# Five modulation tiles multiplied on ScalarE, and four reorderings, in a two-block transformer kernel

### What is the reference?

```python
c_act = silu(c)
mods = split(c_act @ w_ada + b_ada, 9)             # 72 tiles of 128 columns
h = rms_norm(x, g_ffn1) * (1 + sc1) + sh1
x = x + 0.5 * gt1 * swiglu(h, w1_gu, w1_down)      # FFN 1, then mixer and FFN 2
...
x = x + token_mixer(rmsnorm(x), ...)               # 4 HGRN heads, 4 mLSTM heads
x = x + cross_attention(rmsnorm(x), rmsnorm(mem), w_xq, w_xkv, w_xo)
x = x + square(relu(rmsnorm(x) @ w_up)) @ w_down
return rmsnorm(x)
# an mLSTM head: h = (scores @ v) / max(|den|, ...), forward and backward in time,
# then a norm over the head (square, mean, power -0.5), times a sigmoid gate
```

### Which lines change?

- Two more slots for modulation tiles (laid over the gate and operand buffers), and five of the eleven tiles of VectorE multiplied by ScalarE, 128 columns at a time, in place; VectorE still folds them.
- In the HGRN groups, TensorE's two items a unit stand one chunk later in most units; five of VectorE's final residual pieces move with them.
- The last mLSTM blocks: VectorE's first and last decay multiplies of head 3 stand ahead of other work, ScalarE takes the value work of a unit ahead of the decay exponentials, TensorE turns the previous head back after the last pair instead of ahead of it, and ScalarE does a dummy Ln ahead of the last head.
- The last four modulation tiles of the first FFN's last part are taken every second unit instead of in the first four.

```diff
-PE_TILES, HEAD_SLOTS = (0, 1, 2, 5, 8), 6
+PE_TILES, HEAD_SLOTS = (0, 1, 2, 5, 8), 8
+ACT_TILES = DVE_TILES[4:9]
...
+            def tile_scale(a):
+                w = head_tile[a % HEAD_SLOTS]
+                act.wait_ge(tile_landed[a % HEAD_SLOTS], 16 * (a // HEAD_SLOTS + 1))
+                for c in range(DC):
+                    ws = slice(c * P, (c + 1) * P)
+                    ins = nc.scalar.activation(w[:, ws], w[:, ws], ACT.Copy, scale=cact[:, c:c + 1])
+                ins.then_inc(tile_scaled, 1)
...
             for c in range(DC):
-                split(V_XK + c + 2)
+                if c > 1:
+                    split(V_XK + c + 2)
+                if DVE_TILES[c + 3] in ACT_TILES:
+                    tile_scale(DVE_TILES[c + 3])
...
             for c in range(DC):
                 kv_evac(V_XK + c, xk[:, c, :])
-                tile_mul(DVE_TILES[c + 2])
-                split(V_XK + c + 2)
-                tile_fold(DVE_TILES[c + 2])
+                if c == 0:
+                    tile_mul(DVE_TILES[3])
+                    tile_fold(DVE_TILES[3])
+                elif 1 < c < 7:
+                    tile_fold(DVE_TILES[c + 2])
+                elif c == 7:
+                    tile_mul(DVE_TILES[10])
+                if c > 0:
+                    split(V_XK + c + 2)
+                if c == 6:
+                    tile_mul(DVE_TILES[9])
+                if c > 5:
+                    tile_fold(DVE_TILES[c + 3])
...
-                        if f == 0 and 2 <= c < 2 + ADA_TAIL:
-                            ada(ADA_PART[part + 1] - ADA_TAIL + c - 2)
+                        if f == 0 and tail_tile(part, c, 2) is not None:
+                            ada(tail_tile(part, c, 2))
...
-                    unit_part(v, H, 0, 2)
+                    c0, c1 = {0: (2, 6), 4: (3, 6)}.get(sl, (3, 7))
+                    unit_part(v, H, 0, c0)
                     if sl == 0 and h > 0:
                         hg_values(h - 1)
                     hg_item(h, 2 * sl)
                     group_turn(v - 1)
-                    unit_part(v, H, 2, 6)
+                    unit_part(v, H, c0, c1)
...
-                    unit_part(v, H, 6, DC)
+                    unit_part(v, H, c1, DC)
...
-            turn_back(2)
             pair(3, 3)
-            unit_part(V_WO2, G, 0, 3, first=(op_ready, J_Y2))
+            unit_part(V_WO2, G, 0, 2, first=(op_ready, J_Y2))
+            turn_back(2)
+            unit_part(V_WO2, G, 2, 3, first=(op_ready, J_Y2))
...
             after_unit(U + 15)
             head_hi(NH2 + 2)
+            nc.scalar.activation(ln_ready[:], eps_col[:], ACT.Ln)
             forward(3)
...
+            decayed(3, 0)
+            both(2)
             split_next(U + 15)
-            both(2)
             operand_lo(J_Y2 + NH2 + 1, NH2 + 1)
-            decayed(3, 0)
             decayed(3, 1)
             decayed(3, 2)
             after_unit(U + 15)
+            decayed(3, 3)
             ml_out(2)
-            decayed(3, 3)
```

More of the change, by code:

```diff
@@ L68, with folded @@
 ADA_PART = (16, 36, 56, 72)
-PE_TILES, HEAD_SLOTS = (0, 1, 2, 5, 8), 6
+PE_TILES, HEAD_SLOTS = (0, 1, 2, 5, 8), 8
 DVE_TILES = [a for a in range(16) if a not in PE_TILES]
+ACT_TILES = DVE_TILES[4:9]
+def folded(a):
+    return 3 * DVE_TILES.index(a) + 3 - sum(t <= a for t in ACT_TILES)
 PART_LEN = 44
@@ L81, in raw_of @@
     base, k, gu = V_FFN1 + PART_LEN * part, v - V_FFN1 - 24 * part, 2 * FF_PARTS[part]
+    if part == 2 and k >= gu:
+        return base + gu + k + (k - gu + 1) // 2
     return base + 2 * k if k < gu + ADA_TAIL else base + gu + ADA_TAIL + k
@@ L86, in raw_of_ada, with tail_tile @@
     part = sum(a >= start for start in ADA_PART[1:])
-    return V_FFN1 + PART_LEN * part + 2 * (a - ADA_PART[part]) + 1
+    base, k, gu = V_FFN1 + PART_LEN * part, a - ADA_PART[part], 2 * FF_PARTS[part]
+    return base + 2 * gu + 3 * (k - gu) + 1 if part == 2 and k >= gu else base + 2 * k + 1
+def tail_tile(part, c, shift=0):
+    k = c - shift
+    if part == 2:
+        k = ADA_TAIL - 1 if shift and c == DC - 1 else k // 2 if k % 2 == 0 else -1
+    return ADA_PART[part + 1] - ADA_TAIL + k if 0 <= k < ADA_TAIL else None
 def step_of(a):
@@ L158, in build @@
         eps2_col = sb("eps2_col", [P, 1])
+        ln_ready = sb("ln_ready", [P, 1])
         stat = sb("stat", [P, 2, 6, 4])
@@ L165, in build @@
         normed = [sb(f"normed{i}", [P, S]) for i in range(2)]
-        gate_in = [sb(f"gate_in{i}", [P, S]) for i in range(2)]
-        opnd = [sb(f"opnd{i}", [P, S]) for i in range(2)]
+        gated_in = sb("gated_in", [P, 4 * S])
+        gate_in = [gated_in[:, i * S:(i + 1) * S] for i in range(2)]
+        opnd = [gated_in[:, (2 + i) * S:(3 + i) * S] for i in range(2)]
         WORK = 16100
@@ L239, in build @@
         head_tile = [work[:, i:i + D] for i in (0, 12 * S, 14 * S, 18 * S + 4, 20 * S + 4, 22 * S + 4)]
+        head_tile += [gated_in[:, i:i + D] for i in (0, 2 * S)]
         ident = con[:, CON["ident"]:CON["ident"] + P]
@@ L268, in build @@
         evac = [sem(f"evac{i}") for i in range(2)]
-        ada_step, tile_step = sem("ada_step"), sem("tile_step")
+        ada_step, tile_step, tile_scaled = sem("ada_step"), sem("tile_step"), sem("tile_scaled")
         tile_landed = [sem(f"tile_landed{i}") for i in range(HEAD_SLOTS)]
@@ L441, in _ @@
                     load_at(u, u if kc == DC else c, kc)
-                    if c < ADA_TAIL:
-                        load_at(u + 1, u + 1 if kc == DC else u0 + 4 * kc + c)
+                    if tail_tile(part, c) is not None:
+                        load_at(u + 1, u + 1 if kc == DC else u0 + 4 * kc + c // 2)
             def run(v0, v1, w0, kc=DC):
@@ L653, in _ @@
             split(V_XK + 1)
+            def tile_scale(a):
[5 more added lines that the diff above has]
+                ins.then_inc(tile_scaled, 1)
+            split(V_XK + 2)
             stats(N_MEM)
+            split(V_XK + 3)
             for c in range(DC):
-                split(V_XK + c + 2)
+                if c > 1:
+                    split(V_XK + c + 2)
+                if DVE_TILES[c + 3] in ACT_TILES:
+                    tile_scale(DVE_TILES[c + 3])
                 if c < DC // 2:
@@ L996, in _ @@
             decays(3, 0, 1)
-            after_unit(U + 14)
             forward(2)
-            decays(3, 1, 2)
+            group_unit(U + 14)
+            split_next(U + 15)
             group_values(U + 14)
-            decays(3, 2, NB)
+            decays(3, 1, NB)
             token_norm(2)
@@ L1221, in swiglu @@
                                 ALU.mult, ALU.mult).then_inc(fsq_done, 1)
-                        if f == 0 and c < ADA_TAIL:
-                            ada(ADA_PART[part + 1] - ADA_TAIL + c)
+                        if f == 0 and tail_tile(part, c) is not None:
+                            ada(tail_tile(part, c))
                     if f == 0:
@@ L1268, in tile_fold @@
                     n = D >> (k + 1)
-                    dve.wait_ge(tile_step, 3 * DVE_TILES.index(a) + k + 1)
+                    if k == 0 and a in ACT_TILES:
+                        dve.wait_ge(tile_scaled, ACT_TILES.index(a) + 1)
+                    else:
+                        dve.wait_ge(tile_step, folded(a) - 2 + k)
                     nc.vector.tensor_tensor(w[:, 0:n], w[:, 0:n], w[:, n:2 * n], ALU.add).then_inc(tile_step, 1)
@@ L1280, in _ @@
                 tile_fold(a)
+            split(V_XK + 2)
+            tile_mul(DVE_TILES[2])
+            tile_fold(DVE_TILES[2])
             dve.wait_ge(rstd_done, N_MEM + 1)
@@ L1296, in _ @@
                 kv_evac(V_XV + c, x_vT[c % 2])
-                if c == 0:
-                    tile_mul(DVE_TILES[10])
                 if c < 2:
                     split(V_XV + c + 2)
-                if c == 0:
-                    tile_fold(DVE_TILES[10])
                 if c == 1:
@@ L1693, in _ @@
                     unit_evac(v)
-                    if 5 * h + sl < DC:
-                        x_final(5 * h + sl)
+                    if h < 2 and sl > 0:
+                        x_final(4 * h + sl - 1)
             U = V_ML
@@ L1963, in tile_sum @@
             def tile_sum(a):
-                pe.wait_ge(tile_step, 3 * DVE_TILES.index(a) + 3)
+                pe.wait_ge(tile_step, folded(a))
                 w = head_tile[a % HEAD_SLOTS]
@@ L1997, in _ @@
             for c in range(DC):
-                unit(V_XV + c, M, n=MEM)
-                for a in {0: (13,), 1: (14, 15)}.get(c, ()):
-                    modulation(a)
+                if c == 1:
+                    unit_part(V_XV + 1, M, 0, 4, n=MEM)
+                    modulation(15)
+                    unit_part(V_XV + 1, M, 4, DC, n=MEM)
+                else:
+                    unit(V_XV + c, M, n=MEM)
+                if c == 0:
+                    modulation(13)
+                    modulation(14)
                 if c > 0:
@@ L2297, in _ @@
             values_over(1, 1)
+            pair(1, 2)
```

(9 more changed lines are left out.)

### Where does the old version spend its time?

One profiled execution on the slowest core, in us unless ns is written; L12 is line 12 of the kernel. 1 busy time (PEld: TensorE's weight loads), 2 busy tenths in 40 slices (PEclk: granted clock), 3 DMA queues, 4 the chain that ended last, 5 costly groups with the idle time before them and its releaser, 6 DMA issues.

```text
span 2232.5 us, 27086 instructions
## 1 busy us (share of the span) xinstructions
PE 2184.5 (98%) x10104; PEld 1772.0 (79%) x10104; DVE 1233.3 (55%) x1987; ACT 824.3 (37%) x1247; POOL 93.7 (4%) x73
## 2 busy tenths in 40 slices
PE   8999999999999999999999999999998999999998
PEld 7988888877777778878888887888776778888886
DVE  7886776764666434443333355566765454343443
ACT  4522222242333343342222235344576344232333
POOL 2000000010000000010000021000001001000001
PEclk9999999999999999999999999999999999999999
DMA  8654454532222222323333332112232212323322
GB/s 311 217 192 165 162 180 158 177 104 79 75 67 76 76 75 91 98 76 94 97 100 97 95 93 87 40 55 61 72 85 95 76 52 90 103 91 99 96 92 76
DMA packets 65497, 235.79 MB, mean 106 GB/s; under 512 B 7208, under 2 KB 9384, under 8 KB 64624
## 3 DMA queue, kind: packets, MB, share of 16 engines
q1 hardware_dynamic: 61344, 220.90, 30.5%
q0 software_dynamic: 1872, 11.36, 1.5%
q10 hardware_dynamic: 2176, 2.10, 0.3%
HBM read 230.12 MB, written 4.21 MB: 105 GB/s over the span
## 4 chain that ended last, share of the span: by engine, by line
PE 89%; DVE 6%; ACT 3%; issue 1%; DMA 1%; SPq 0%; ACTq 0%; DVEq 0%
PE bank L1859 24%; PE bank L1861 23%; PE bank L1860 23%; PE bank L1896 2%; PE bank L1898 2%; PE bank L1897 2%; PE bank L2180 2%; PE bank L2040 1%; PE bank L2065 1%; DVE wlo L1086 1%; DVE work L1095 1%; DMA raw<-w 1%; PE bank L2051 1%; PE bank L2195 1%; ACT whi L538 1%
## 5 line engine op out<-in xcount | busy, mean ns | idle before, releaser
L1859 PE MATMUL bank<-hhi,whi 128*128 128x512 f32 x1504 | 597.3, 397 | 1.4 <-DVE wlo L1086 1.3
L1086 DVE TENSOR_TENSOR wlo<-raw,whi 128x1024 fp32r<-128x1024 f32 (+1 forms) x353 | 428.8, 1215 | 288.0 <-ACT whi L538 285.3
L1861 PE MATMUL bank<-hhi,wlo 128*128 128x512 f32 x1504 | 586.6, 390 | 0.0
L1860 PE MATMUL bank<-hlo,whi 128*128 128x512 f32 x1504 | 586.3, 390 | 0.0
L538 ACT ACTIVATE whi<-raw 128x1024 fp32r<-128x1024 f32 (+1 forms) x353 | 368.3, 1043 | 478.0 <-PE bank L1861 415.9
L1859 PE MATMUL bank<-ghi,whi 128*128 128x512 f32 (+1 forms) x944 | 362.1, 384 | 10.1 <-DVE wlo L1086 6.5
L1860 PE MATMUL bank<-glo,whi 128*128 128x512 f32 (+1 forms) x944 | 357.9, 379 | 0.0
L1861 PE MATMUL bank<-ghi,wlo 128*128 128x512 f32 (+1 forms) x944 | 357.9, 379 | 0.0
L1859 PEld LDWEIGHTS bank<-hhi,whi 128*128 128x128 f32 x1504 | 282.5, 188 | 70.2 <-issue 9.1
L1861 PEld LDWEIGHTS bank<-hhi,wlo 128*128 128x128 f32 x1504 | 282.3, 188 | 59.7
L1860 PEld LDWEIGHTS bank<-hlo,whi 128*128 128x128 f32 x1504 | 282.6, 188 | 59.1 <-issue 2.6
(11 more groups left out here) (280 smaller groups left out, 2020.7 us busy)
## 6 DMA issues: line engine op xcount, KB each, us to landing
raw<-w SPq DMA_DIRECT2D x393, 512.0 KB, 3.6
work<-w SPq DMA_DIRECT2D x16, 512.0 KB, 6.8
raw<-w SPq DMA_DIRECT2D x16, 384.0 KB, 3.2
xT<-x_t POOLq DMA_DIRECT2D x1, 2048.0 KB, 9.0
kv_hbm<-work POOLq DMA_DIRECT2D x2, 1024.0 KB, 5.3
work<-rows_hbm POOLq DMA_DIRECT2D x4, 512.0 KB, 5.5
work<-kv_hbm POOLq DMA_DIRECT2D x2, 1024.0 KB, 6.4
y_t<-xT ACTq DMA_DIRECT2D x8, 256.0 KB, 3.0
```

What stands on the lines that cost most here:

```text
L1086: nc.vector.tensor_tensor(wlo[v % 2][:, 0:kc * P], raw[u % 4][:, 0:kc * P], whi[v % 2][:, 0:kc * P].bitcast(F32), ALU.subtract).then_inc(w ...
L1859: nc.tensor.matmul(dst, wh[:, ws], hi[:, c, :], start=c == 0, stop=False)
L1860: nc.tensor.matmul(dst, wh[:, ws], lo[:, c, :], start=False, stop=False)
L1861: ins = nc.tensor.matmul(dst, wl[:, ws], hi[:, c, :], start=False, stop=c == kc - 1)
```

### How long did it take before?

| | us |
|---|---|
| median of 3 runs (2231.91 to 2235.0) | 2234.76 |
| the profiled execution, its span | 2234.3, 2232.5 |
| busy PE, DVE, ACT | 2184.5 (98%), 1233.3 (55%), 824.3 (37%) |
| share of the chain of waits: PE, DVE, ACT | 89%, 6%, 3% |
| PE in 0 to 250 us, waits for a tile transfer | 6.2, once |
| PE in 0 to 250 us, waits for DVE's low part of an operand | 3.6, once |

### What did the forecast say?

The prediction took TensorE, 98% busy, to bound the kernel, so only gaps could be won: 3 (head) + 2.4 (HGRN) + 3.4 (mLSTM end) = 8.8 us, giving 2226.0 us, 0.4% faster, range 2219.0 to 2232.5 us.

### Faster or slower?

New time over old: 0.9974, so close to no change.

The change makes the kernel faster, by a quarter to a third of a per cent.

| | runs | median us | kernel before beside it | ratio, 95% interval |
|---|---|---|---|---|
| whole change, first measurement | 6 | 2227.53 | 2232.11 (6 runs) | 0.9974 [0.9964, 0.9984] |
| whole change, second measurement | 8 | 2225.39 | 2232.08 (13 runs) | 0.9968 [0.9957, 0.9979] |

A forecast was written before the change was run, and what follows sets the result against it.

The forecast's parts named there:

- HGRN, forecast 2.4 us: HGRN heads: one more chunk of own work covers TensorE's 0.83 us wait once a head, three heads, about 2.4 us.
- Head, forecast 3 us: Head: five multiplies, 5.7 us, leave VectorE for ScalarE; half of that, about 3 us, reaches TensorE.
- two more slots: Head: they should start earlier the tile transfer for which TensorE waits once, 6.2 us; no separate gain given.
- End of the mLSTM heads, forecast 3.4 us: End of the mLSTM blocks, TensorE idle 7.7 us in 40: decay swap, early Ln and later turn back gain 3.4 us.
- The Ln table load of 1.28 us: End of the mLSTM blocks: the load after the last squares on the chain, 1.28 us, is done ahead of them.
- The swap of the last decay multiply with the previous head's output: End of the mLSTM blocks: the decay starts 1.8 us late behind that output on VectorE; the change swaps them.
- the turn back behind the last pair: End of the mLSTM blocks: moving the turn back there gives a few tenths of a us.
- The spread of four modulation tiles, forecast nothing: First FFN's last part: spreading the modulation tiles should move nothing measurable.
- The slower side, forecast with 2239 us: Head: ScalarE's multiplies delay its splits 2 us in each of five units, losing 10 us; 2239 us, chance 0.05 slower.

### Why was the prediction right, and where it was not?

**The total.** Forecast were 2226.0 us and 0.4%. Two measurements gave 2227.53 us with 0.26% and 2225.39 us with 0.32%, both in the range of 2219.0 to 2232.5 us and faster by more than 0.2%. That the time came within 0.6 to 1.5 us was in part luck: the forecast took 8.8 us off 2234.76 us, the median of three runs, and later sets of the kernel before had 2231.5 to 2232.9 us; a base some 2 to 3 us too high met a gain that was forecast about as much too large. The main cause of the measured gain is that TensorE waits less in three places, and by parts it is 0.3 to 1 us in the head, 2.9 us in the HGRN heads and 1.4 us at the end of the mLSTM heads, 4.6 to 5.3 us in all. The largest and best shown is the HGRN part: the stretch from the first values product to the last takes 145.5 or 145.6 us in all six records of kernels that have it and 147.7 or 147.8 us in all four that don't. The intervals of the two totals reach from 3.6 to 8.0 us and from 4.7 to 9.6 us, so they hold that sum; a rest of 0.5 to 2.5 us between it and the 5.8 and 7.1 us of the totals is not assigned to any part. The parts are read from stretches inside the records: each of the three measured alone had a median only 1.2 us under the kernel before, and each interval reached from a gain of about 3 us to a loss of about 1 us.

**HGRN, forecast 2.4 us: right in mechanism, slightly low.** The forecast read one wait of 0.83 us a head, in three heads, and one more chunk of the engine's own work was to cover it. The wait of the item for VectorE's update fell from 0.8 to 0.2 us, and the stretch over the three heads got 2.3 us shorter; but a fourth such wait stood in the first group and fell by 0.6 us too, which makes 2.9 us. The first group's 0.6 to 0.7 us stand at equal granted clock in the eight of ten records that have a counterpart.

**Head, forecast 3 us: over-sized, measured 0.3 to 1 us in three pairs of records with like granted clock.** The step said that half of the 5.7 us of multiplies taken from VectorE would reach TensorE. VectorE did get free (67.66 to 61.62 us busy in 12 to 88 us with that part alone), and ScalarE took the multiplies in its idle time without holding TensorE up, 12 us more work. But VectorE then waited 8.9 us for TensorE's units instead of 2.1 us. TensorE had been busy 73.82 of those 76 us already, 74.76 afterwards: 0.9 us was what it won (1.1 us in the mean of all records). The second half of the step, that two more slots would start the awaited tile transfer earlier, did not show: TensorE waited 5.1 to 6.5 us for it with six slots and 5.2 to 5.7 us with eight. The chain had shown VectorE for a stretch of 7 us only, and the forecast carried that over to the whole head. The 2.8 us by which the first FFN unit came earlier in the first record were mostly not the change's: untouched heads had it at 85.9 to 88.7 us (mean 87.4), heads with the change at 84.6 to 87.9 us (mean 85.8).

**End of the mLSTM heads, forecast 3.4 us, measured 1.4 us.** Three terms. The Ln table load of 1.28 us did leave the chain and gave 0.8 us, since the denominators came 0.6 us later behind other work of VectorE. The swap of the last decay multiply with the previous head's output was to give 1.8 us and gave 0.6: counted from the first pair, the decay starts at 96.3 us instead of 96.9, and that is the output's own time. The rest of the 1.8 us was not the output's doing. The decay still stood behind a split, which starts at 94.5 to 94.6 us with and without the change, and VectorE waited 3.63 us there for ScalarE, which was at the previous head's norm with two table loads of 1.28 us. With the decay ahead of the split as well, it started at once and the stretch took 105.0 us instead of 105.7. The forecast also lacked that what comes earlier ahead of that split is lost at it: the last head's first values product starts 1.4 us earlier, after its first decay was moved ahead (that this move alone did it was not isolated), the turn back behind the last pair brings the pair some 0.4 us more, and the last pair ends 1.9 us earlier (so the gap from it to its decay grew from 1.8 to 3.2 us). At the last values product 0.5 us are left, which are the swap's; with the 0.8 us of the table load they are the 1.4 us, to rounding.

**The spread of four modulation tiles, forecast nothing: right.** Alone it gave 1.0006 [0.9996, 1.0015], and the whole change with and without it took 2225.39 and 2224.91 us side by side. A first comparison of runs taken at different times had made it look like a loss of 3.6 us (2227.53 against 2223.89 us), with falls of the granted clock to match in two records; a third and a fourth record with the spread had no fall at 460 to 470 us, and side by side no loss is left that the noise would let one see. A cost of 2 to 3 us is not excluded: the interval of the spread alone reaches 3.3 us.

**The slower side, forecast with 2239 us,** in which ScalarE's multiplies would hold up its splits, did not come: in 12 to 88 us TensorE waited 0.3 us for a split in the kernel before, and for none in the kernel with the head's part alone.

The Trainium skill, "ScalarE: Activation LUTs", section "What ACT_TABLE_LOAD costs", gives about 1283 ns for the load and about 1380 ns for a drain, 2.66 us a switch. The trace agrees with the first (1.28 us) and not with the second: in the kernel before the load starts at 1702.62 us and the Ln at 1703.92, 1.30 us later. What an earlier load can save here is 1.3 us, and 0.8 us arrived.

### What carries over to other kernels?

Before you give a freed engine's time to the bottleneck, look at how idle the bottleneck is in that stretch: TensorE had 2.2 idle us of 76 in the head, so 5.7 us of relief on VectorE could not bring 3. When an instruction is late, list everything that stands ahead of it on its engine and ask of each what it waits for; moving it past one neighbour gives only that neighbour's own time, 0.6 us of 1.8 here, when the next one is the one that waits. Effects of 0.1 to 0.3% are to be read from stretches between the same two events in several records, sorted by the granted clock of the stretch, and two kernels are to be measured side by side: one pair of records showed 2.9 us for the head where about 1 us was the change's, and two sets of runs taken at different times showed 3.6 us for a spread that came to 0.5 us side by side.

### What did the runs show of the hardware that was not expected?

- The granted clock falls in the middle of a kernel that is 98% busy, at the same places but not by the same amount: in 1390 to 1400 us, with at most 0.14 us of idle time in the window, it was 0.53 to 0.97 in ten records. The stretch around it, from a norm to the first HGRN values product, follows the clock of 1385 to 1405 us: with the HGRN items moved it took 86.2 or 86.3 us at 0.91, 87.9 us at 0.83 (three records) and 89.5 us at 0.74. In the window from 1380 to 1390 us TensorE had idled 0.5 to 0.6 us, in every record. Why one record falls further than another stays open. The Trainium skill, "TensorE: Matmul & The Clock Gate", Part 1, says that the number of slow matmuls at a kernel's start differs from run to run of the same kernel; here the stretch at the low clock differs between two records of the whole change in the middle of the kernel as well (0.58 and 0.78).
- Behind the last turn back the clock fell in four of the six records with the HGRN part (0.74 to 0.88 in the lowest window of 10 us; the stretch from the turn back to the norm took 45.0 to 45.4 us against 43.4 in the kernel before) and in none of the four without it. Whether the earlier arrival has to do with it, or chance, stays open; it wasn't isolated. Of the five records of the whole change's form it fell in the three with the spread of modulation tiles and not in the two without it, but also in the one with the HGRN items alone, which has no spread.
- The first FFN (first unit to the next norm's sum) took from 379.3 to 381.5 us in the ten records: 380.0 to 381.5 us in the four with the spread, which lies at its end, and 379.3 to 381.1 us in the six without. In two of the four, with 381.5 and 380.4 us, the granted clock fell at its end (0.91 in 455 to 475 us, 1.00 in the other eight); the rest is left unexplained.
